# Differential attention of the second block: ScalarE squares for the head norm, later filling products, and one weight split moved into the routing

## The edit

The squares of 15 of the 16 heads' outputs go from DVE to ACT, into an activation with a sum, at ACT's step five behind the unit. The mean, the normalization, the transposes and the split of a finished query block come two steps later, except for the last block. The 96 filling products end at step 17 and not at step 15: four of the steps with six have four now, and there are two more steps with four. The two DVE halves of the low part of the experts' third piece go from steps 24 and 28 into the routing.

```
             e.scalar_tensor_tensor(dst, ps[:, 0:128], RI2[:, m:m + 1], dst, ALU.mult, ALU.add).then_inc(s("v_fin"), 1)
+            if m < 31:
+                return
             e.wait_ge(s("v_fin"), UD + m + 1)
             e.tensor_tensor_reduce(out=DIAG3[:, 0, :], in0=dst, in1=dst, scale=1.0, scalar=0.0, op0=ALU.mult, op1=ALU.add,
                                    accum_out=SO[:, 4 * i + h:4 * i + h + 1]).then_inc(v_c.sem, v_c.up())
...
-        FILL = [12] * 2 + [6] * 8 + [4] * 6
+        FILL = [12] * 2 + [6] * 4 + [4] * 12
...
-            if n in (14, 22, 30):
-                pe_mx_T(e, (n - 14) // 8)
+            if n in (16, 24, 32):
+                pe_mx_T(e, (n - 16) // 8)
...
         def act_diff_between(e, n):
-            if n in (15, 23, 31):
-                act_mx_high(e, (n - 15) // 8)
+            if n in (17, 25, 33):
+                act_mx_high(e, (n - 17) // 8)
+
+            m = n - 5
+            if m % 2 and 0 < m < 31:
+                i, h = DIFF[m][0:2]
+                e.wait_ge(s("v_fin"), UD + m + 1)
+                if m > 1:
+                    e.wait_ge(s("a_so"), m // 2)
+                e.activation(DIAG3[:, 1, :], MX[:, i, h * 128:(h + 1) * 128], ACT.Square, accum_out=SO[:, 4 * i + h:4 * i + h + 1]
+                             ).then_inc(s("a_so"), 1)
...
         def dve_mx_mean(e, i):
             e.wait_ge(v_c.sem, v_c.n)
+            e.wait_ge(s("a_so"), (4, 8, 12, 15)[i])
...
-            if n % 8 == 3 and n >= 11:
-                dve_mx_mean(e, (n - 11) // 8)
-            if n in (12, 20, 28):
-                dve_mx_norm(e, (n - 12) // 8)
-            if n in (16, 24, 32):
-                dve_mx_low(e, (n - 16) // 8)
+            if n in (13, 21, 29, 35):
+                dve_mx_mean(e, (n - 13 + 2) // 8)
+            if n in (14, 22, 30):
+                dve_mx_norm(e, (n - 14) // 8)
+            if n in (18, 26, 34):
+                dve_mx_low(e, (n - 18) // 8)
...
-            if n in (24, 28):
-                dve_expert_half(e, 2, (24, 28).index(n), (24, 28).index(n) + 3)
...
             best(0)
             rows(1)
+            dve_expert_half(e, 2, 0, 3)
             add(2, 1)
             places(0)
+            dve_expert_half(e, 2, 1, 4)
             add(3, 0)
             mean(2)
             rows(2)
```

## The program it belongs to

```
s = einsum('bhcqd,bhckd->bhcqk', qblk, kt) * scale        # 4 heads, 2 components c
a = softmax(where(mask, s, -inf))
w = a[:, :, 0] - lam * a[:, :, 1]
o = einsum('bhqk,bhkv->bhqv', w, vt)                      # 128 values for each head
o = o * rsqrt(mean(o * o) + EPS) * subln * (1.0 - lambda_init)
h = h + concatenate([o, p_out]) @ w_out
logits = rms_norm_2(h, ffn_norm) @ w_router + b_router    # the routing: top 4 of 32 experts
hdn = (up + 1.0) * (gt * sigmoid(1.702 * gt))             # each expert: x@w_gate, x@w_up, hdn@w_down
```

## The kernel as it stood

| | before |
|---|---|
| time, median of 3 runs | 2161.56 us (2161.49 to 2166.43) |
| time of the profiled execution | 2165.34 us |
| span of the profiled execution | 2163.5 us |
| PE busy | 2093.9 us (97%) |
| DVE busy | 1535.7 us (71%) |
| ACT busy | 1377.9 us (64%) |
| chain that ended last | PE 91%, DVE 4%, issue 1%, ACT 1%, DMA 1% |

### Its profile

One profiled execution on the slowest core, in us unless ns is written; L12 is line 12 of the kernel. 1 busy time (PEld: TensorE's weight loads), 2 busy tenths in 40 slices (PEclk: granted clock), 3 DMA queues, 4 the chain that ended last, 5 costly groups with the idle time before them and its releaser, 6 DMA issues.

```text
span 2163.5 us, 31915 instructions
## 1 busy us (share of the span) xinstructions
PE 2093.9 (97%) x10614; PEld 1733.6 (80%) x10614; DVE 1535.7 (71%) x1844; ACT 1377.9 (64%) x1840; POOL 260.6 (12%) x265
## 2 busy tenths in 40 slices
PE   7997899999999999979999999999999999999999
PEld 7886888888888887768888888888888888888877
DVE  4245844232333687688989898989898989898974
ACT  3146745222323445458888888888888888888873
POOL 0000000000000000021212121212121212121210
PEclk9998999999999999989999999999999999999999
DMA  5240112222323221369999999999999999999971
GB/s 186 63 146 20 59 49 88 98 98 88 106 99 120 88 98 40 138 251 362 376 355 375 358 371 354 368 364 372 354 369 364 368 365 367 358 369 360 368 280 41
DMA packets 86176, 511.27 MB, mean 236 GB/s; under 512 B 17285, under 2 KB 18393, under 8 KB 28506
## 3 DMA queue, kind: packets, MB, share of 16 engines
q1 hardware_dynamic: 71312, 487.61, 60.3%
q0 software_dynamic: 9824, 17.86, 3.3%
q10 hardware_dynamic: 4970, 4.86, 0.8%
HBM read 503.44 MB, written 23.07 MB: 243 GB/s over the span
## 4 chain that ended last, share of the span: by engine, by line
PE 91%; DVE 4%; issue 1%; ACT 1%; DMA 1%; ACTq 0%; SPq 0%; POOL 0%; POOLq 0%; DVEq 0%
PE PS L2551 16%; PE PS L2553 16%; PE PS L2552 16%; PE PS L256 10%; PE PS L258 10%; PE PS L257 10%; PE PS L2548 2%; PE PS L2448 1%; PE PS L2561 1%; PE PS L1156 1%; PE PS L1866 1%; DVE AR L1127 1%; PE PS L1085 1%; PE PS L1796 0%; PE PS L1803 0%
## 5 line engine op out<-in xcount | busy, mean ns | idle before, releaser
L2442 DVE TENSOR_TENSOR WL<-RING,WH 128x2048 fp32r<-128x2048 f32 x385 | 873.1, 2289 | 95.1 <-ACT WH L2422 91.9
L2422 ACT ACTIVATE WH<-RING 128x1024 fp32r<-128x1024 f32 x770 | 806.0, 1059 | 184.7 <-PE PS L2553 178.9
L2551 PE MATMUL PS<-WH,RA 128*128 128x512 f32 x1540 | 639.7, 415 | 0.0
L2553 PE MATMUL PS<-WH,RA 128*128 128x512 f32 x1540 | 601.2, 390 | 0.0
L2552 PE MATMUL PS<-WL,RA 128*128 128x512 f32 x1540 | 600.6, 390 | 0.0
L2553 PEld LDWEIGHTS PS<-WH,RA 128*128 128x128 f32 x1540 | 289.7, 188 | 62.9
L2552 PEld LDWEIGHTS PS<-WL,RA 128*128 128x128 f32 x1540 | 290.4, 189 | 58.9
L2551 PEld LDWEIGHTS PS<-WH,RA 128*128 128x128 f32 x1540 | 291.4, 189 | 54.6
L256 PE MATMUL PS<-WH,RA 128*128 128x512 f32 (+2 forms) x592 | 230.2, 389 | 7.0 <-POOLq L2742 3.4
L258 PE MATMUL PS<-WH,RA 128*128 128x512 f32 (+2 forms) x592 | 226.7, 383 | 0.0
L257 PE MATMUL PS<-WL,RA 128*128 128x512 f32 (+2 forms) x592 | 226.4, 382 | 0.0
(11 more groups left out here) (386 smaller groups left out, 2357.4 us busy)
## 6 DMA issues: line engine op xcount, KB each, us to landing
RING<-w_experts SPq DMA_DIRECT2D x390, 1024.0 KB, 7.3
RING<-w_front SPq DMA_DIRECT2D x60, 1024.0 KB, 4.9
X<-x SPq DMA_DIRECT2D x4, 512.0 KB, 5.8
acc_scr<-X SPq DMA_DIRECT2D x4, 512.0 KB, 6.2
xs_scr<-AR SPq DMA_DIRECT2D x4, 512.0 KB, 3.7
X<-acc_scr SPq DMA_DIRECT2D x4, 512.0 KB, 5.1
out<-X SPq DMA_DIRECT2D x8, 256.0 KB, 2.0
AR<-AR ACTq DMA_DIRECT2D x12, 128.0 KB, 2.4
```

The costliest lines, as they stand in the source:

```text
L2422: e.activation(WH[:, m % 3, v], RING[:, m % 6, v], ACT.Copy).then_inc(s("m_hi"), 1)
L2442: e.tensor_tensor(WL[:, m % 3, :], RING[:, m % 6, :], WH[:, m % 3, :].bitcast(F32), ALU.subtract).then_inc(s("m_lo"), 1)
L2551: e.matmul(PS[bank][:, :], lhs[0][:, kr + k, :], WH[:, m % 3, c], start=False, stop=False)
L2553: x = e.matmul(PS[bank][:, :], lhs[1][:, kr + k, :], WH[:, m % 3, c], start=False, stop=(stop and k == 3))
```

## Forecast, written ahead of the run

PE is full to about 840 us; from step 16 a loop with DVE's share largest bounds. Gains of 2.5 and 1.7 us make 4.2, less 0.7 in routing: 3.5 us off 2161.56, so 2158.0 us, range 2153.5 to 2163.5.

## Timing with the edit

Run time stayed within half a per cent, down by 0.24%.

| | before | after |
|---|---|---|
| time, median of 18 runs each, side by side | 2163.19 us (2158.84 to 2166.43) | 2158.06 us (2155.01 to 2160.95) |
| ratio | 1 | 0.9976, 95% interval 0.9969 to 0.9983 |
| span of the profiled execution | 2163.5 us | 2155.1 us |

A forecast was written before the change was run, and what follows sets the result against it.

The forecast's parts named there:

- The size and the verdict: Whole kernel: 3.5 us less, 2158.0 us from 2161.56; chances 0.22 faster, 0.72 the same, 0.06 slower.
- a bound of 0.3%: Whole kernel: faster by over 0.3% would need 6.5 us, nearly all PE idle time from 840 us to the attention's end.
- Half of the DVE time taken off shows, 2.5 us: Attention after step 16: some 5.0 us of squares and weight halves leave DVE, and half, 2.5 us, is counted as gain.
- The filling products are worth 1.7 us: Attention: eight products move from steps where PE is full into steps where it idles, worth 1.7 us.
- its 4.2 us: Attention: DVE time and moved products together gain 4.2 us, near what the idle time of PE allows.
- the granted clock of 0.90: Attention from step 16 on: granted clock dips to 0.90 while PE idles and DVE is busy; no time attached.
- The routing gives back 0.7 us: Routing: the moved weight halves make the addition at 908.73 us come 0.7 us later, delaying the next choice of experts.
- The way to a slower kernel: Attention: ACT becomes the limit, the mean waits for 15 squares of half a microsecond, 2169 us; chance of slower 0.06.

## Looking back

### Why the time came out as forecast, and which step was wrong

The main cause of the gain: PE stood still for 8.2 us in the second attention before and for 2.5 us after, because the pieces of work of over 2 us in a row on DVE no longer leave PE without products. Three waits behind such pieces, 5.0 us together (2.14, 1.63 and 1.23 us), are 0.8 us after the change. The attention shrank from 74.80 us to 68.58 us in the traces, and the kernel from 2163.19 to 2158.06 us.

**The size and the verdict: right, the time to 0.1 us by luck.** The forecast was 3.5 us less than 2161.56 us and so a time of 2158.0 us, with no change beyond a bound of 0.3% as the likeliest. The ratio was 0.9976 (0.9969 to 0.9983): a gain clear of the noise, but within that bound. It was 5.1 us and not 3.5 us, and the kernel before took 2163.19 us beside it, 1.6 us more than the forecast started from; the two differences cancel.

**Half of the DVE time taken off shows, 2.5 us: roughly right, a bit high.** The forecast took half of the 5.0 us of squares and weight halves that leave DVE behind step 16. With the squares alone back on DVE the attention took 0.93 us more, with the two weight halves alone back in it 1.10 us more, together 2.03 us, each measured in one trace with all the rest of the change in place. The times of the runs do not show either: 0.9971 and 0.9969 of the kernel before, where the change has 0.9976.

**The filling products are worth 1.7 us: right in size, for a sharper reason.** With the old filling the attention took 1.73 us more. The forecast counted PE time moved into idle time anywhere in the stretch. The trace shows one place: behind DVE's weight split of 2.29 us at step 15 PE waited 2.14 us, and with products in steps 16 and 17 it waits 0.29 us.

**The step that failed: the two-step shift was not in the sum at all.** The forecast gave the later normalization, transposes and split no term, and held its 4.2 us for near what PE's idle time allows. That idle time was 8.18 us in the attention, of which 5.71 us went. The kernel before with that shift alone, and with all its work left on DVE, already had an attention of 73.05 us, 1.75 us less, and stalls of PE of 5.38 us. That is as much as any other part gave in the traces, and the runs with the shift alone took 0.9976 of the time (0.9964 to 0.9987), the ratio of the whole change. In steps 20 and 28 of the old order DVE did a normalization (1.13 us) and then a weight half (1.22 us) before it could look at the next logits, and PE waited 1.63 and 1.23 us behind them. The shift to steps 22 and 30 parted them.

Moving only those two halves to steps 21 and 29 cut the first stall to 0.50 us, with a new one of 0.58 us behind a half in its later step, and made the second vanish, so the collision was the cause of most of both. It brought all stalls to 6.23 us, against 5.38 us with the shift. The attention itself took 75.40 us, as the clock was down twice in that trace, so that run shows the cause of the waits and not a shorter attention. Where the shift won the rest was not isolated; the traces point to a third pair, in step 24, the split of a query block (0.68 us) and a weight half, behind which PE waited 1.19 us where the pair stayed and 0.74 us where the shift parted it, and to the last wait for ACT, 0.89 against 0.29 us.

**The clock was seen and not priced.** The forecast quoted the granted clock of 0.90 and gave it no term. In both traces of the kernel before the clock fell to its lower level, 1.2 of 2.4 GHz, right behind the wait of 2.14 us, and in the second of them again at 863 us. The two traces have the same stalls, so the second fall is priced at 1.76 us (76.56 against 74.80 us). After the change the clock did not fall in the attention. Against the second trace the attention won 8.0 us, of which 5.7 us are stalls; the rest goes with the clock. The changed kernel with the old filling had the same wait of 2.14 us and kept its clock, so a fall does not follow from one such wait alone; what decides it is left open. The Trainium skill, "TensorE: Matmul & The Clock Gate", Part 1, says that the activity monitor's window is free-running and "doesn't reset when your kernel starts". The runs here fit that without testing it: two executions of one kernel, with equal stalls, had one fall and two.

**The routing gives back 0.7 us: about right in one pair of traces, not settled.** The forecast let the two weight halves push back the additions of the routing. It took 27.54 us after and 26.94 us before, 0.6 us more, in traces whose clock in this stretch fell at about the same point, to 0.5 some 21 us behind its start. But the same routing took 26.97 us in the changed kernel with the old filling, where the clock fell 24 us behind the start, so the loss lies between nothing and 0.6 us in these traces. The addition behind the second weight half came 0.4 us later against the scaling of the router's weights (9.47 against 9.06 us), where the forecast had 0.7 us.

**The way to a slower kernel did not come.** The forecast's was ACT as the new limit, with the mean waiting for its squares, and 2169 us. ACT was busy at most 9.06 us in the stretches of 10 us from 840 to 870 us. Fifteen squares cost it 0.49 us each, the sum included, close to the half microsecond of the forecast. The mean waited for them once, 0.47 us at 836 us, where PE was full, and PE's waits for ACT's copies of the transposed scores fell from 2.0 to 0.4 us.

**From the attention to the time.** The attention won 6.2 us against the first trace of the kernel before and 8.0 us against the second; less the 0.6 us in the routing that is 5.6 to 7.4 us, where the runs gave 5.1 us (3.7 to 6.7). Other stretches differ between executions by as much: the attention began at 808.6 us and at 812.1 us in two traces of the unchanged kernel.

### What to carry to other kernels

In a pipeline of short steps, list the bottleneck engine's waits one by one and look at what stood in front of each on the releasing engine: two long pieces in one step can cost more than many small ones. Here the shift by two steps, which takes no work away, won 1.75 us of the attention, and fifteen squares taken off DVE 0.93 us. Put the filling products behind the longest single piece, not where they happen to fit. Count the fall of the granted clock behind such waits as a possible cost of its own, and trace the unchanged kernel twice before a difference of 1 or 2 us is given to a part.

### What was not expected of the hardware

The granted clock of the unchanged kernel differed between two executions with the same stalls: 3.4 us at the lower level in one, 6.8 us in the other, for 74.80 and 76.56 us. The times go with the clock as well: of 25 executions of the unchanged kernel, the three with a mean granted clock of 0.987 took 2159.2 to 2162.5 us, and the four with 0.983 took 2165.2 to 2167.6 us. The clock also fell in the middle of the routing in some traces and not in others: that stretch took 26.94 and 27.02 us in the two traces of the kernel before, and 29.73 us in the kernel with the shift alone, whose code there is the same and whose clock was below full between 899 and 903 us and between 913 and 917 us, before it fell at 923 us.
